# The rotary half-swap of q and k as a permutation matmul instead of on-chip copies

**Profile.** The page is one execution under the profiler, slowest core; times in us unless marked ns, Lnnn a source line. Parts: engine busy times, 40 slices in busy tenths (PEclk is TensorE's granted clock), DMA queues, the critical chain, the costliest instruction groups (busy, mean ns, idle before and its releaser), DMA issues.

```text
span 1289.3 us, 23503 instructions
## 1 busy us (share of the span) xinstructions
PE 1248.2 (97%) x9302; PEld 949.3 (74%) x9302; DVE 594.6 (46%) x1269; ACT 369.4 (29%) x802; POOL 138.1 (11%) x204
## 2 busy tenths in 40 slices
PE   8999999999999999999999999999999999999998
PEld 6777866787687676767767787677966866767776
DVE  3555457654645533321245654566446454252212
ACT  2243212422233153410224333134233233433001
POOL 0111014020120110000001120320101101100000
PEclk9999999999999999999989999999999999999999
DMA  5732026402311585445236322544123025752621
GB/s 187 229 111 92 26 88 186 128 22 70 103 29 41 158 257 181 127 150 177 67 121 173 104 68 58 153 120 115 35 67 100 16 86 164 255 168 79 212 98 37
DMA packets 143368, 150.05 MB, mean 116 GB/s; under 512 B 15737, under 2 KB 130463, under 8 KB 143261
## 3 DMA queue, kind: packets, MB, share of 16 engines
q1 hardware_dynamic: 139644, 138.67, 35.6%
q0 software_dynamic: 3616, 9.89, 2.6%
HBM read 135.11 MB, written 11.07 MB: 113 GB/s over the span
## 4 chain that ended last, share of the span: by engine, by line
PE 87%; DVE 4%; issue 4%; ACT 2%; POOL 1%; DMA 0%; SPq 0%; ACTq 0%; DVEq 0%; POOLq 0%
PE psum L1082 56%; PE psum L1009 5%; PE psum L1246 2%; PE psum L1240 2%; PE psum L1225 2%; PE psum L1145 2%; PE psum L1358 1%; PE psum L1124 1%; ACT arena L1648 1%; POOL arena L2725 1%; PE psum L1591 1%; DVE arena L2254 1%; PE psum L1413 1%; PE psum L1202 1%; PE psum L1425 1%
## 5 line engine op out<-in xcount | busy, mean ns | idle before, releaser
L1082 PE MATMUL psum<-x_a,ring 128*128 128x288 f32 x1296 | 340.9, 414 | 0.5 <-DVE x_a L2106 0.4
L1082 PE MATMUL psum<-x_b,ring 128*128 128x288 f32 x1296 | 338.0, 411 | 0.9 <-issue 0.8
L1082 PEld LDWEIGHTS psum<-x_a,ring 128*128 128x128 f32 x1296 | 241.3, 192 | 73.4 <-issue 11.3
L1082 PEld LDWEIGHTS psum<-x_b,ring 128*128 128x128 f32 x1296 | 239.5, 190 | 73.0 <-issue 12.6
L1648 ACT ACTIVATE arena<-psum 128x512 f32<-128x512 f32 (+9 forms) x206 | 96.8, 488 | 201.6 <-PE psum L1009 75.4
L1082 PE MATMUL psum<-z,ring 128*128 128x288 f32 x384 | 103.0, 413 | 0.0
L1082 PEld LDWEIGHTS psum<-z,ring 128*128 128x128 f32 x384 | 69.7, 190 | 22.0 <-issue 4.9
L1009 PE MATMUL psum<-consts,arena 128*128 128x128 f32 (+2 forms) x446 | 65.8, 281 | 9.3 <-DMA arena<-in_x_prompt 4.8
L1009 PEld LDWEIGHTS psum<-consts,arena 128*128 128x128 f32 (+2 forms) x446 | 51.9, 145 | 30.2 <-issue 12.6
L1082 PE MATMUL psum<-merged,ring 128*128 128x288 f32 x256 | 62.6, 407 | 3.2 <-issue 2.1
L1648 ACT ACTIVATE arena<-arena 128x256 f32<-128x256 f32 (+7 forms) x104 | 44.8, 463 | 65.1 <-DVE arena L2579 34.5
(11 more groups left out here) (339 smaller groups left out, 1585.3 us busy)
## 6 DMA issues: line engine op xcount, KB each, us to landing
ring<-in_w_in SPq DMA_DIRECT2D x72, 1024.0 KB, 5.3
ring<-in_w_branch SPq DMA_DIRECT2D x24, 512.0 KB, 3.5
arena<-in_cache_k SPq DMA_DIRECT2D x32, 256.0 KB, 3.1
arena<-in_cache_v SPq DMA_DIRECT2D x32, 256.0 KB, 3.2
ring<-in_w_out SPq DMA_DIRECT2D x8, 1024.0 KB, 7.7
ring<-in_w_pg SPq DMA_DIRECT2D x8, 1024.0 KB, 5.0
arena<-in_state_dn SPq DMA_DIRECT2D x8, 512.0 KB, 8.4
out_dn_sample<-arena POOLq DMA_DIRECT2D x8, 512.0 KB, 4.1
```

The costliest lines, as they stand in the source:

```text
L1082: ins = mm(out[:, 0:NTOK], lhs, rhs(k), **flags)
```

**Starting point.**

- time, median of 3: 1289.91 us (1289.88 to 1291.19)
- profiled execution, time / span: 1291.19 us / 1289.3 us
- TensorE matmuls busy: 1248.2 us (97%)
- VectorE busy: 594.6 us (46%)
- ScalarE busy: 369.4 us (29%)
- chain of work that ended last: PE 87%, DVE 4%, issue 4%, ACT 2%
- DMA: 150.05 MB, mean 116 GB/s

**Reference program.**

```python
def rmsnorm(x, g, eps=NORM_EPS):
    xf = x.astype(F32)
    y = xf * lax.rsqrt(jnp.mean(xf * xf, axis=-1, keepdims=True) + eps)
    return (y * g.astype(F32)).astype(x.dtype)
...
q_c = rope_partial(rmsnorm(q_c.reshape(B, L, H_C, D_C), lp['qn_c']), pos)
k_c = rope_partial(rmsnorm(k_c.reshape(B, L, H_C, D_C), lp['kn_c']), pos)
```

**Patch.** The twelve copies, their buffer and the turned gains go. A constant 128 x 128 matrix (swap, signs included) takes their place: VectorE first multiplies by gain and inverse root, TensorE multiplies the result by the matrix into four PSUM banks, and VectorE multiplies that by sin, the normed value by cos, and adds. The fetches of the first cache pages come ahead of c_rms in the list, and FILL, the number of fillers before each step, is new throughout (its numbers are cut below to the first of each list).

```diff
+    swap = np.zeros((128, 128))
+    for h in range(2):
+        for j in range(8):
+            swap[64 * h + 8 + j, 64 * h + j] = -1.0
+            swap[64 * h + j, 64 * h + 8 + j] = 1.0
+    put("swap", swap)
...
-            cos[r:r + 8], sin[r:r + 8] = np.cos(ang), (2 * half - 1) * np.sin(ang)
+            cos[r:r + 8], sin[r:r + 8] = np.cos(ang), np.sin(ang)
...
-    add("c_rms", 0)
-    add("c_rms", 1)
     for q in range(4):
         if q < 2:
             add("c_fetch_k", q)
         add("c_fetch_v", q)
+    add("c_rms", 0)
+    add("c_rms", 1)
     add("c_rope", 0)
     add("c_rope", 1)
...
-FILL = [0, 0, 24, 9, 9, 23, 0, 0, 15, 0, 0, 13, 15, 6, 10, 2, 14, 3, 1, 0, 14, 3, 0, 0, 0, 0, 0, 0, 0, 0, 0, 1, 0, 0,
+FILL = [0, 0, 32, 1, 8, 11, 13, 9, 10, 0, 0, 9, 10, 0, 20, 2, 14, 3, 0, 1, 15, 3, 0, 0, 0, 0, 0, 1, 0, 0, 0, 0, 0, 0,
...
-                for to, of, n in turned:
-                    a = PAT["qn_c"]
-                    sp.dma_start(CGS[to:to + n, :], PT[of:of + n, a:a + 2]).then_inc(S.sem("hist_loaded"), 16)
...
-            def c_rms(l, i):
-                evicted(sp, "p_c", l, 4 * i + 3)
-                sp.wait_ge(S.sem("b_done"), S.count("b_done"))
-                sp.wait_ge(S.sem("b_snew"), S.count("b_snew"))
-                for to, of, n in turned:
-                    sp.dma_start(CSW[to:to + n, i, :, :], QC[of:of + n, 4 * i:4 * i + 4, :]).then_inc(S.sem(f"c_sw{i}"), 16)
...
+            def c_rope(l, i):
+                pe.wait_ge(S.sem("inv_roots"), S.count("inv_roots"))
+                pe.wait_ge(S.sem("c_rope"), S.count("c_rope", S.at - 1))
+                pe.wait_ge(S.sem("c_n"), S.count("c_n"))
+                for h in range(4):
+                    ins = mm(M[h][:, 0:NTOK], C("swap"), QC[:, 4 * i + h, :], start=True, stop=True)
+                ins.then_inc(S.sem("c_sw"), 1)
...
             def c_rms(l, i):
-                dve.wait_ge(S.sem(f"c_sw{i}"), S.count(f"c_sw{i}"))
-                dve.wait_ge(S.sem("squares"), S.count("squares"))
-                q, sw = QC[:, 4 * i:4 * i + 4, :], CSW[:, i, :, :]
-                stt(sw, sw, CGS[:, i:i + 1], bc(C("sin"), 1, [128, 4, NTOK]), MUL, MUL)
-                link(stt(q, q, P(("qn_c", "kn_c")[i]), bc(C("cos"), 1, [128, 4, NTOK]), MUL, MUL))
-                tt(q, q, sw, ADD).then_inc(S.sem("c_turned"), 1)
-                dve.wait_ge(S.sem("c_turned"), S.count("c_turned"))
+                dve.wait_ge(S.sem("inv_roots"), S.count("inv_roots"))
+                q = QC[:, 4 * i:4 * i + 4, :]
+                stt(q, q, P(("qn_c", "kn_c")[i]), SQ[i][:, :, :], MUL, MUL).then_inc(S.sem("c_n"), 1)
+                dve.wait_ge(S.sem("c_n"), S.count("c_n"))
 
             def c_rope(l, i):
                 q = QC[:, 4 * i:4 * i + 4, :]
-                dve.wait_ge(S.sem("inv_roots"), S.count("inv_roots", pos[("c_rms", l, i)]))
-                tt(q, q, SQ[i][:, :, :], MUL).then_inc(S.sem("c_rope"), 1)
+                dve.wait_ge(S.sem("c_sw"), S.count("c_sw"))
+                tt(SQ[i][:, :, :], PS[:, 3:7, 0:NTOK], bc(C("sin"), 1, [128, 4, NTOK]), MUL)
+                link(tt(q, q, bc(C("cos"), 1, [128, 4, NTOK]), MUL))
+                tt(q, q, SQ[i][:, :, :], ADD).then_inc(S.sem("c_rope"), 1)
                 dve.wait_ge(S.sem("c_rope"), S.count("c_rope"))
```

More of the change, by code:

```diff
@@ L117 @@
     "params_loaded": {"params_load": (16 * (len(PROWS) + 5), None)},
-    "hist_loaded": {"params_load": (64, None), "b_hist": (112, None)},
+    "hist_loaded": {"params_load": (64, None), "b_hist": (16, None)},
     "lora_loaded": {"b_hist": (32, None)},
@@ L195 @@
     "c_max": {"c_score": (1, None), "c_sprob": (1, None)},
-    "c_turned": {"c_rms": (1, None)},
+    "c_n": {"c_rms": (1, None)},
     "c_o": {"c_pv": (1, None)},
@@ L210 @@
     "c_ssc": {"c_past": (1, None)},
-    "c_sw0": {"c_rms": (96, lambda st: st[2] == 0)},
-    "c_sw1": {"c_rms": (96, lambda st: st[2] == 1)},
+    "c_sw": {"c_rope": (1, None)},
     "corrected": {"a_u": (1, None), "b_u": (1, None)},
@@ L632, in program @@
         PH = sb("params_half", [128, NPAR])
-        CGS = sb("turned_gains", [128, 2])
         HP = sb("head_params", [4, 4])
@@ L720, in program @@
         CSQ = CKT[:, :, :, :].rearrange("p s a n -> p (s a n)")[:, 0:4 * NTOK].rearrange("p (a n) -> p a n", a=4)
-        CSW = CKT[:, :, :, :].rearrange("p s a n -> p (s a n)")[:, 4 * NTOK:12 * NTOK].rearrange("p (i a n) -> p i a n", i=2, a=4)
         SQ = (CSQ, CVN[:, :, :].rearrange("p a n -> p (a n)")[:, 0:4 * NTOK].rearrange("p (a n) -> p a n", a=4))
@@ L827, in program @@
         y_banks = lambda m: (M[3], M[4], M[0]) if m // 4 else (M[0], M[1], M[2])
-        turned = [(h + to, h + of, n) for h in (0, 64) for to, of, n in ((0, 8, 8), (8, 0, 8), (16, 16, 48))]
         block = ctx.enter_context(nc.Block())
@@ L919, in b_hist @@
                 sp.dma_start(HROWS[0:8 * NF, 0, :], A["state_rwkv_shift"][l].rearrange("s (m n) -> (s m) n", n=128)).then_inc(S.sem("hist_loaded"), 16)
-                sp.wait_ge(S.sem("param_done"), S.count("param_done"))
-                for to, of, n in turned:
-                    a = PAT["qn_c"]
-                    sp.dma_start(CGS[to:to + n, :], PT[of:of + n, a:a + 2]).then_inc(S.sem("hist_loaded"), 16)
                 sp.wait_ge(S.sem("tri_up"), S.count("tri_up"))
@@ L994, in _ @@
             do = dict(x_in=x_in, params_load=params_load, a_conv=a_conv, b_hist=b_hist, b_scale=b_scale,
-                      c_rms=c_rms, c_fetch_k=c_fetch_k, c_fetch_v=c_fetch_v, p_up=p_up, y_out=y_out)
+                      c_fetch_k=c_fetch_k, c_fetch_v=c_fetch_v, p_up=p_up, y_out=y_out)
             for i, st in enumerate(order):
@@ L1615, in _ @@
                       b_kk=b_kk, b_bonus=b_bonus, b_pairs=b_pairs, b_nat=b_nat, b_st=b_st, b_s0=b_s0, b_w=b_w, b_u=b_u, b_y=b_y,
-                      b_fin=b_fin, b_norm5=b_norm5, b_sout=b_sout, b_sdec=b_sdec, c_rms=c_rms, c_nat=c_nat, c_score=c_score,
+                      b_fin=b_fin, b_norm5=b_norm5, b_sout=b_sout, b_sdec=b_sdec, c_rms=c_rms, c_rope=c_rope, c_nat=c_nat, c_score=c_score,
                       c_prob=c_prob, c_pv=c_pv, c_out=c_out, c_keys=c_keys, c_past=c_past, c_sprob=c_sprob, c_spv=c_spv, c_sout=c_sout, y_out=y_out)
```

**Predicted.** The prediction took TensorE, never idle in the changed stage, to set its time. From 1289.9 us it added 8.4 for matmuls and 1 for uncovered VectorE passes, less 2 for the new list: 1297.3 us, range 1292.5 to 1301 us.

**Effect.** The kernel now needs 1.0% more time.

The changed kernel takes 1301.66 us (median of 4, 1301.18 to 1306.65) against 1289.89 us: ratio 1.0100, 95% interval 1.0074 to 1.0128, so 11.8 us more (9.5 to 16.5), and slower, clear of noise. The time lies 0.7 us above the range given.

A forecast was written before the change was run, and what follows sets the result against it.

The forecast's parts named there:

- The main cause: Rotary steps: four added matmuls in each of two steps in two layers are new TensorE work, 8.4 us.
- what the removed copies had cost: Rotary stage: VectorE waited 9.53 us for 12 copies per layer, TensorE did not, so removal gives nothing back directly.
- the term for the new list: Whole kernel: new fill numbers win back 2 us of the 41 us that TensorE idles.
- a list that is much better: Whole kernel: new list closes say 12 us of idle time, nothing sticks out, about 1286.3 us; chance of faster 0.08.
- The term of 1 us for what sticks out: Rotary stage: VectorE's passes and new order lie under projection matmuls, except 1 us allowed for what is not covered.

**Why the prediction was wrong.**

**The main cause was named and priced rightly.** The prediction said that TensorE never rests in the rotary stage, so that four more matmuls in each of four steps would cost their own time, 8.4 us. Added alone to the kernel before, they cost 7.6 us (5.0 to 10.1); in the trace of the changed kernel each step holds TensorE for 2.02 us, 8.1 us in all, and the rotary stages are 7.9 us longer. This is about two thirds of the 11.8 us that were measured, and what the removed copies had cost came back nowhere, since VectorE had waited for them and TensorE had not. A matmul of 288 columns takes 2.02 / 4 = 0.505 us here. The Trainium skill, "FP8 and Floating Point Precision", TensorE Precision Notes, says that full float32 takes four passes through the array; by the 2.4 GHz of the granted clock an estimate is 4 x 288 / 2.4 = 480 ns, and the trace lies 5% above it.

**The step that failed is the term for the new list.** The prediction let the new fill numbers (how many projections stand before each step) win back 2 us of TensorE's idle time. They lost some 2.5 to 3: the changed kernel with its swap matmuls cut to a stub, which itself takes some 0.7 us, still took 3.1 us more (0.5 to 5.5) than the kernel before, and the trace of the changed kernel itself is, outside the rotary stages, 2.8 us longer than that of the kernel before. TensorE's idle time, which was to shrink by 2 us, grew from 41.1 to 43.1 us, 0.8 us of it in the first 20 us. The prediction worked the 2 us out from no row, and it weighed a list that is much better but none that is worse. The error of some 5 us in this term is more than the 4.4 us by which the sum fell short of 1301.7 us; an allowance of 1 us for VectorE's passes, which was not needed, made up for some of it.

**Where the list lost it.** The largest single place is one whose work the change never touched, 26 steps of the delta-net's sampled tokens; only their fill numbers are new. Ahead of its step of 32x32 matmuls the new numbers put 24 projections where the old had put 27. TensorE then waited 1.22 us for VectorE (0.73 us before), went on with matmuls of 32x32, and its granted clock fell to half (1.2 GHz) for 6.83 us. These 26 steps lost 2.8 us by that in the traces of the changed kernel and of the kernel before with these numbers. In layer 1, where the profiled execution kept full speed, the same numbers saved 0.5 us, so the half speed itself cost about 3.3 us. With only these 26 numbers put back, the changed kernel took 1298.3 us for 1301.7 us, and its half speed there was gone: it was then 8.0 us over the kernel before (5.9 to 9.9), as much as the matmuls cost; with only these put into the kernel before, the half speed came and the time rose by 2.2 us (0.1 to 4.1), a shorter half-speed stretch of 3.41 us behind it being spared. The Trainium skill, "TensorE: Matmul & The Clock Gate", Terms, puts the penalty of throttled time at that time multiplied by the share of pulses withheld; an estimate by that is 6.83 x 0.5 = 3.4 us, and the traces agree.

**The term of 1 us for what sticks out was not needed.** The prediction allowed it for VectorE's passes that no projection covers. TensorE was busy for 39.97 of 40 us in layer 1 and 29.97 of 30 us in layer 2, with 9 to 10 projections (4.5 to 5 us) ahead of each dependent step against three passes of 1.36 us.

**What stays open.** Which of the things that the new numbers change brings the fall of the clock is not shown: with the same numbers and the same wait of 1.2 us the clock stayed full in layer 1 of the changed kernel, and over all profiled executions it fell in 5 of 8 such places, and in none of 8 with the old numbers. The trace puts another 1.8 us net into small waits that came or went (for the eviction of projections, for the merge, for copies of ScalarE), which no run took apart; part of that came with the list and part may be chance. The measured difference itself is known to within 9.5 to 16.5 us. The executions of the changed kernel with a mean granted clock of 0.993 to 0.994 took 1299.5 to 1301.9 us, the one with 0.988 took 1306.65 us, so that how often the half speed comes is part of its time. Whether the old list as a whole would be better for the changed kernel can't be said: put in everywhere outside the stage, it made it slower by some 8 us, with waits that neither list had shown in its own kernel.

**What to carry to other kernels.**

On an engine that is busy 97% of the time, work moved onto it costs its own duration at back-to-back pace (here 0.25 us a record, not the 0.41 us that a record lasts), and the waits that went from another engine paid nothing. A tuned list of filler work is part of the kernel: when it is written anew, count it as a risk on both sides, and compare the granted clock stretch by stretch. Before two profiles are compared, subtract the start: about 2.4 of 10.7 us were hidden by a different one here.

**What the runs showed of the hardware.**

TensorE's clock fell to half with no long idle time: in the 10 us before the fall the engine's records covered 8.78 us, and its one wait was 1.22 us, ahead of matmuls of 32x32. With the same numbers and a wait of 1.21 us, and 8.79 us covered in the 10 us up to the same point of the program, the clock stayed full in layer 2 of the kernel before with the new list outside the attention stage, so that these figures do not tell a fall from none. In all, the half speed came in 5 of the 8 places with these numbers and in none of the 8 with the old ones. The half-speed stretches inside the executions measured 3.41, 6.83 or 10.24 us (the last near the start of that same execution). Whether one of them changes what comes later is not settled: with a stretch of 6.83 us at 816 us (or 813 us), the 3.41 us that the kernel before shows at 858 us was absent, but it was also absent where none came at 816 us, in the changed kernel with the 26 old numbers.
